# A two-way recurrence with alternating update banks, and an output stage whose first tiles are prepared before it begins

## Chip, cores and metric

The kernel runs on one core of a Trainium2 chip. Its time is the device time of one execution in microseconds (us). Engines are TensorE (PE; its weight loads are PEld), VectorE (DVE), ScalarE (ACT), GpSimd (POOL) and SyncE (SP), which here issues most of the DMAs. The kernel before took 3592.77 us, the median of three runs (3590.75 to 3596.95).

## The reference, cut to what matters

The model has two layers over 2048 latent tokens and 256 context tokens of width 1024. The first layer is attention and a Fourier mixer; the second is an mLSTM, a linear recurrence with a matrix as its state, run forward and backward. The change lies in the second layer, in the recurrence over the latent tokens and in what follows it. Per chunk of 128 tokens, per head (4 heads of 256) and per direction:

```
s   = (q @ k.T) * d_w
num = s @ v + inter_w * (q @ c_mat)
den = sum(s) + inter_w * (q @ n_vec)
out = num / max(|den|, exp(-m_t))
c_new = decay * c_mat + (k * w).T @ v          # the state update
n_new = decay * n_vec + sum(k * w)
```

and after it, per tile of 128 tokens:

```
y = sigmoid(o) * (h_forward + h_backward) * silu(z)     # the gate product was prepared earlier
x = layer_norm(ALPHA * x + g * (y @ w_out)) * gain + bias
```

The state that the last chunks leave is not used by anything.

## The kernel before, in words

**The recurrence (`mlstm`, from L3109).** The chunks of the context, 16 units of update alone, come first. Then come 128 units, numbered u = 0 to 127: eight turns (v) of two chunks (p), two directions (d) and four heads (hh). Four units with the same v, p, d are a group. Forward chunks go up, backward chunks down, so in the first four turns each pair of token tile and head is met for the first time: its key is transposed, the scores are computed and kept in `held`. In the later half (u from 64) the scores come from `held`, and a unit has less work:

- TensorE: `outputs(u)`, the product of weights `sw` and values (L3357, into `pin`) and of query and state (L3362, into `pst`); then `update` (L3322), two products of key and weighted values `vw` into one pair of banks, `pup`.
- ScalarE: the decay `dw` (L3232), the copy of the state's product `inter` (L3239), and the quotient `h` (L3247).
- VectorE: the weights `sw` (L3287), the sum `total` (L3295), the denominator and its reciprocal (L3299, L3301) and the state's update (L3278), which reads `pup`.
- GpSimd: the weighted values `vw` (L3186, a ring of three), the sum of bound and mask once per group (L3180), a low part of the output weights once per turn (L2621), and the store of a finished group of `h` (L3192), the last one too.

The order on each engine is written out by hand; engines meet through semaphores. In the later half update n waits until the state update n-1 has read `pup`. In the first half the banks `tps` hold the transposed keys; later they are free. `pin` and `pst` already alternate between two banks there.

At the recurrence's end GpSimd waits for all its stores, and the block ends on all engines. Then the output stage (`mixer_out`, layer 1, from L2853) starts its own block.

**The output stage.** 16 tiles of 128 tokens, in order 0 to 15. Per tile n: SP loads the two directions' `h` and the gate (L2906, L2907; 512 KB each) and the residual (L2912); GpSimd sums the directions (L2983); VectorE multiplies by the gate into `mo_y` (L3048); TensorE transposes (L3098, 8 of them); ScalarE takes the high part (L2954) and VectorE the low part (L3052); TensorE multiplies, 48 products of 512 columns (L319 to L321); then VectorE, GpSimd and again VectorE normalise, GpSimd adds the bias and SP stores (L2923). Loads are double buffered: the load of n+2 waits for VectorE's product of tile n. TensorE takes the transposes of n+1 ahead of the products of n. On GpSimd, in order: sum of n+2, then the deviation and bias of n-1. The first two and last two tiles are written out, those between run in a loop of two tiles (`over_turns`).

Of the kernel before, what the change touches and what calls it, by code (L numbers as in the profile page):

```python
# [1872 lines left out]

def tile(fn, count, n, p, v, step):

    q = (p + step) % 2
    w = v + (p + step - q) // 2
    if not isinstance(n, int) or 0 <= n + step < count:
        fn(n + step, q, w)
# [776 lines left out]

def fourier(nc, m, a, s, keep, out_weights, four, early, mixer):
# [193 lines left out]
def mixer_out(nc, m, a, s, keep, layer, out, out_weights, following=None, four=None, early=None):  # L2851
# [7 lines left out]
    NIN = 2 if L0 else 3  # L2859
    ins = early.ins if L0 else m.sb(tag + "in", [P, 2, NIN, D])  # L2860
    x = m.sb(tag + "x", [P, 2, D])
    y = ins[:, :, 0, :] if L0 else m.sb(tag + "y", [P, 2, D])
    y_hi, y_lo = m.sb(tag + "y_hi", [P, 2, KD, P], F32R), m.sb(tag + "y_lo", [P, 2, KD, P], F32R)
    gate = m.sb(tag + "gate", [P, 2 if L0 else 1, D])
    gain, beta = m.sb(tag + "gain", [P, D]), m.sb(tag + "beta", [P, D])
    r = m.sb(tag + "r", [P, D])
# [7 lines left out]
    if L0:  # L2874
        m.sems += early.sems
    in_ld, x_ld, y_done, x_used = early.in_ld if L0 else m.sem(tag + "in_ld", 2), m.sem(tag + "x_ld", 2), m.sem(tag + "y_done", 2), m.sem(tag + "x_used", 2)
    tr_done, hi_done, lo_done = m.sem(tag + "tr"), m.sem(tag + "hi"), m.sem(tag + "lo")
    mm_done, chain, var_done, rstd_done = m.sem(tag + "mm"), m.sem(tag + "chain"), m.sem(tag + "var"), m.sem(tag + "rstd_d")
    nrm_done, fin_done, stored, ready, h_sum = m.sem(tag + "nrm"), m.sem(tag + "fin"), m.sem(tag + "stored", 2), m.sem(tag + "ready"), m.sem(tag + "hsum")
# [4 lines left out]
    first = lambda n: isinstance(n, int) and n == 0  # L2884
    with m.block() as block:  # L2885

        @block.sync
        def _(sp):
# [6 lines left out]
            def inputs(n, p, v):  # L2895

                if not L0:
                    sp.wait_ge(y_done[p], v)
                else:
                    sp.wait_ge(lo_done, n - 1)  # L2900
                rows = bass.ds((n + t0) * P, P)
                if L0:
                    early.load(sp, p, rows)
                else:
                    for d in range(2):
                        sp.dma_start(ins[:, p, d, :], s["h"][d, bass.ds(n * P, P), :]).then_inc(in_ld[p], 16)  # L2906
                    sp.dma_start(ins[:, p, 2, :], s["proj1"][rows, C1_GATE:]).then_inc(in_ld[p], 16)  # L2907

            def residual(n, p, v):

                sp.wait_ge(x_used[p], v)
                sp.dma_start(x[:, p, :], x_src[bass.ds((n + t0) * P, P), :]).then_inc(x_ld[p], 16)  # L2912

            def before():
                if not L0:
                    inputs(0, 0, 0)
                    inputs(1, 1, 0)
                constants()

            def store(n, p, v):  # L2920

                sp.wait_ge(fin_done, n + 1)
                sp.dma_start(out[bass.ds(n * P, P), :], fin[:, p, :]).then_inc(stored[p], 16)  # L2923
# [18 lines left out]
            over_turns(sp, N, before, body, after)  # L2942

        @block.scalar
        def _(act):
            def high_part(n, p, v):
# [7 lines left out]
                nc.scalar.activation(y_hi[:, p], columns(p), ACT.Copy).then_inc(hi_done, 1)  # L2954

            def before():
                high_part(0, 0, 0)
# [4 lines left out]
            over_turns(act, N, before, body)  # L2962
# [4 lines left out]
        def _(pool):  # L2967
# [11 lines left out]
            def gated(n, p, v):  # L2979
                if not L0:  # L2980

                    pool.wait_ge(in_ld[p], 48 * v + 48)
                    nc.gpsimd.tensor_tensor(ins[:, p, 0, :], ins[:, p, 0, :], ins[:, p, 1, :], ALU.add).then_inc(h_sum, 1)  # L2983

            def before():
                gated(0, 0, 0)
                gated(1, 1, 0)

            def body(n, p, v):
                tile(gated, N, n, p, v, 2)  # L2990
# [6 lines left out]
            over_turns(pool, N, before, body, lambda: post(N - 1, 1, N // 2 - 1))  # L2997

        @block.vector
        def _(dve):  # L3000
# [32 lines left out]
            def gated(n, p, v):  # L3033
# [8 lines left out]
                dve.wait_ge(in_ld[p], 48 * v + 48)  # L3042
                if not (isinstance(n, int) and n < 2):

                    dve.wait_ge(tr_done, n - 1)
                if not L0:
                    dve.wait_ge(h_sum, n + 1)
# [467 lines left out]
```

## Time and profile before

| | us |
|---|---|
| median of three runs | 3592.77 |
| the profiled execution | 3590.2 |
| its span, first to last instruction | 3588.4 |
| recurrence, first half of the latent units, ends at about | 3201 |
| recurrence ends (last state update starts) | 3361.5 |
| first product of the output stage | 3386.4 |
| last product of the output stage begins | 3574.3 |

Over the span TensorE is busy 94%, VectorE 66%, GpSimd 50% and ScalarE 38%. The times in the rows are us from the start of the span. A row of the timeline gives start, duration, engine, line, operation, written and read tile, and in brackets how long the engine stood idle before it and whom it waited for. TensorE's matmul of fp32 operands shows as two records (passes) each. The clock column is the granted TensorE clock as a share of the full one.

### The profile page before, as it was taken

Reading aid. Unit: us, or ns where it says so; the run is one execution under the profiler, and the core shown is the slowest. Engines: PE = TensorE matmul, PEld = TensorE weight load, DVE = VectorE, ACT = ScalarE, POOL = GpSimd, SP = SyncE. Lnnn points to the kernel's source line nnn. Section 1 sums busy time; section 2 is a strip of 40 time slices with the busy share of each in tenths; the row PEclk is TensorE's granted clock in tenths of the full one; section 3 lists DMA queues with packets and bytes.
Section 4 is the critical chain, followed back from the end, with each engine's and each line's share of the span. In section 5 each row is a group of like instructions: output and inputs, shape, how many; then the busy total and the mean of one; then the engine's idle time right before and its main releaser. Section 6 shows DMA issues by size and latency. Waiting matters only on the chain. (4 is left out here: it accounts for less than half of the span.)

```text
span 3588.4 us, 49705 instructions
## 1 busy us (share of the span) xinstructions
PE 3368.0 (94%) x16176; PEld 2479.7 (69%) x16176; DVE 2363.6 (66%) x3529; ACT 1358.4 (38%) x2274; POOL 1776.7 (50%) x1214
## 2 busy tenths in 40 slices
PE   7999997799999999999889799799999998999798
PEld 5788885455555555555478699687878786877587
DVE  4666544778877777777767654466565645777566
ACT  3433335444444444444420133234343423654200
POOL 1033213477777777777634334322566313444354
PEclk8999998899999999999999999999999999999899
DMA  5335545411111111111245455565545446777563
GB/s 205 112 111 140 139 144 173 163 33 36 36 36 35 36 36 35 36 36 35 94 153 185 160 171 179 194 200 157 170 137 171 157 154 205 221 223 240 188 228 135
DMA packets 358834, 475.36 MB, mean 132 GB/s; under 512 B 57933, under 2 KB 212445, under 8 KB 358513
## 3 DMA queue, kind: packets, MB, share of 16 engines
q1 hardware_dynamic: 300592, 358.80, 32.0%
q10 hardware_dynamic: 51600, 94.16, 8.5%
q0 software_dynamic: 6448, 19.94, 1.4%
q8 instruction: 107, 1.75, 0.2%
q14 instruction: 87, 0.70, 0.1%
HBM read 337.32 MB, written 135.36 MB: 132 GB/s over the span
## 5 line engine op out<-in xcount | busy, mean ns | idle before, releaser
L2410 DVE TENSOR_REDUCE al_mx<-al_sx 128x1 f32<-128x512 f32 (+1 forms) x960 | 559.1, 631 | 201.8 <-PE al_sx L2513 192.1
L2330 ACT ACTIVATE al_e<-al_st 128x1024 f32<-128x1024 f32 x432 | 443.2, 1027 | 535.4 <-PE al_st L2528 535.3
L2379 POOL TENSOR_TENSOR al_acc_p<-al_acc_p,al_e 128x1024 f32<-128x1024 f32 x188 | 455.7, 2424 | 19.8 <-POOL al_acc_p L2379 0.9
L319 PE MATMUL pb_acc<-p_whi,pb_r_hi 128*128 128x512 f32 x952 | 375.7, 395 | 34.4 <-DVE pb_r_lo L1765 23.7
L2537 PE MATMUL al_acc<-al_e,vres 128*64 128x512 f32 x1728 | 402.5, 601 | 0.0
L321 PE MATMUL pb_acc<-p_whi,pb_r_lo 128*128 128x512 f32 x952 | 372.8, 392 | 0.0
L320 PE MATMUL pb_acc<-p_wlo,pb_r_hi 128*128 128x512 f32 x952 | 372.5, 391 | 0.0
L2527 PE MATMUL al_st<-al_qa,kres 128*128 128x512 f32 x864 | 346.4, 401 | 3.8 <-issue 3.2
L2528 PE MATMUL al_st<-al_qb,kres 128*128 128x512 f32 x864 | 341.1, 395 | 0.0
L1765 DVE TENSOR_TENSOR pb_r_lo<-pb_stg,pb_r_hi 128x512 fp32r<-128x512 f32 x238 | 218.2, 918 | 168.5 <-ACT pb_r_hi L1665 164.5
L2513 PE MATMUL al_sx<-kres,al_qx 128*128 128x512 f32 (+1 forms) x960 | 310.4, 396 | 9.6 <-DVE al_mx L2410 7.5
L2513 PEld LDWEIGHTS al_sx<-kres,al_qx 128*128 128x128 f32 x960 | 170.6, 189 | 171.3 <-issue 114.9
L2373 POOL TENSOR_TENSOR al_acc_p<-al_e 128x1024 f32<-128x1024 f32 x48 | 160.8, 3351 | 223.6 <-ACT al_e L2330 223.6
L2537 PEld LDWEIGHTS al_acc<-al_e,vres 128*64 128x64 f32 x1728 | 111.2, 136 | 211.5 <-issue 195.6
L1665 ACT ACTIVATE pb_r_hi<-pb_stg 128x512 fp32r<-128x512 f32 x238 | 149.4, 628 | 269.8 <-PE pb_acc L321 252.2
L319 PEld LDWEIGHTS pb_acc<-p_whi,pb_r_hi 128*128 128x128 f32 x952 | 179.6, 189 | 79.3 <-DVE pb_r_lo L1765 30.1
L319 PE MATMUL mo_acc<-ow_whi,mo_y_hi 128*128 128x512 f32 x544 | 214.8, 395 | 4.9 <-DVE mo_y_lo L3052 4.9
L321 PE MATMUL mo_acc<-ow_whi,mo_y_lo 128*128 128x512 f32 x544 | 213.0, 391 | 0.0
L320 PE MATMUL mo_acc<-ow_wlo,mo_y_hi 128*128 128x512 f32 x544 | 212.8, 391 | 0.0
L2527 PEld LDWEIGHTS al_st<-al_qa,kres 128*128 128x128 f32 x864 | 162.9, 188 | 70.8 <-issue 29.0
L973 DVE TENSOR_TENSOR pj_h_lo<-pj_hall,pj_h_hi 128x1024 fp32r<-128x1024 f32 x90 | 116.2, 1308 | 138.4 <-ACT pj_h_hi L841 138.4
L321 PEld LDWEIGHTS pb_acc<-p_whi,pb_r_lo 128*128 128x128 f32 x952 | 179.4, 188 | 39.5
(340 smaller groups left out, 7413.2 us busy)
## 6 DMA issues: line engine op xcount, KB each, us to landing
pb_stg<-s_hsum ACTq DMA_DIRECT2D x238, 256.0 KB, 2.7
s_proj<-pb_out SPq DMA_DIRECT2D x72, 256.0 KB, 3.2
p_wst<-in_w1s ACTq DMA_DIRECT2D x18, 1024.0 KB, 5.4
ml_k<-s_proj SPq DMA_DIRECT2D x36, 512.0 KB, 4.4
ml_v<-s_proj SPq DMA_DIRECT2D x36, 512.0 KB, 8.9
hm_w<-in_ada_w SPq DMA_DIRECT2D x16, 1024.0 KB, 7.8
ml_qt<-s_qt SPq DMA_DIRECT2D x32, 512.0 KB, 6.4
s_h<-ml_h POOLq DMA_DIRECT2D x32, 512.0 KB, 8.3
```

The source lines that it names most:

```text
L319: nc.tensor.matmul(out, s_hi, m_hi, start=start, stop=False)
L320: nc.tensor.matmul(out, s_hi, m_lo, start=False, stop=False)
L321: return nc.tensor.matmul(out, s_lo, m_hi, start=False, stop=stop)
L1765: V.tensor_tensor(r_lo[:, g % RING], stg[:, g % NSTG], r_hi[:, g % RING].bitcast(F32), ALU.subtract).then_inc(lo_done, 1)
L2330: nc.scalar.activation(e[:, pair(p, j), :, :], st[(NP * p + j) % 2][:, :, 0:W], ACT.Exp).then_inc(e_done, 1)
L2373: nc.gpsimd.tensor_tensor(acc_p[:], e[:, pair(p, 2)], e[:, pair(p, 5)], ALU.add).then_inc(add_p, 1)
L2379: nc.gpsimd.tensor_tensor(acc_p[:], acc_p[:], e[:, pair(p, j)], ALU.add).then_inc(add_p, 1)
L2410: V.tensor_reduce(mx[:, x:x + 1], slots[x % NSX][:, 0:spans[x % NS][1]], AX.X, ALU.max).then_inc(sx_max, 1)
L2513: mm(slots[x % NSX][:, 0:width], qx[:, p, i * P:(i + 1) * P], kres[:, g, lo:lo + width], start=True, stop=True).then_inc(sx_mm, 1)
L2527: mm(dst[:, t, 0:W], kres[:, g, keys], qa[:, p, :], start=True, stop=False)
L2528: y = mm(dst[:, t, 0:W], kres[:, NKV + g, keys], qb[:, p, :], start=False, stop=True)
L2537: y = mm(acc[t * HD:(t + 1) * HD, 0:W], vres[:, 2 * j + t, g, :], e[:, pair(p, j), t, :], start=(j == 0), stop=(j == NP - 1))
```

## The change

It does five things:

1. In the later half of the latent units (from update 81, counting the 16 of the context), updates alternate between `pup` and `tps`; update n waits for the state update n-2.
2. The last eight units' updates are left out (weighted values, products, state updates): nothing reads that state.
3. In their place the last turn prepares the output stage: SP loads the first two tiles' inputs once enough of `held`, whose memory they share, has been read; GpSimd sums the directions at units 120 and 124; VectorE multiplies by the gate after units 124 and 126; after the last unit TensorE transposes the first tile, ScalarE and VectorE form its high and low parts. The tile order becomes 7 to 15, then 0 to 6, so that the first tiles' rows are stored by then.
4. The last store of `h` is issued by SP, and nothing waits for it until its tile is loaded.
5. The output stage runs written out, without a loop; the gate product is formed in place, so the load of n+2 waits for the transposes of n; the constants are loaded first.

```diff
+class SecondMixerInputs:
+    TILES = [*range(LT // 2 - 1, LT), *range(LT // 2 - 1)]
+    HRING = 3
...
+        with ExitStack() as shared:
+            self.held = right("ml_held", [P, LT, MH, P], shared)
+        self.r = right("mo1_r", [P, D], self.stack)
+        self.ins = right("mo1_in", [P, 2, 3, D], self.stack)
+        self.y_lo = right("mo1_y_lo0", [P, KD, P], self.stack, F32R)
+        self.y_hi = right("mo1_y_hi0", [P, KD, P], self.stack, F32R)
...
+    def load(self, sp, n):
+        t, p = self.TILES[n], n % 2
+        self.group_stored(sp, 2 * t)
+        self.group_stored(sp, 2 * (LT - 1 - t) + 1)
+        for d in range(2):
+            sp.dma_start(self.ins[:, p, d, :], self.s["h"][d, t * P:(t + 1) * P, :]).then_inc(self.in_ld[p], 16)
+        rows = slice((t + CT) * P, (t + CT + 1) * P)
+        sp.dma_start(self.ins[:, p, 2, :], self.s["proj1"][rows, C1_GATE:]).then_inc(self.in_ld[p], 16)
+    def both(self, eng, n):
+        p = n % 2
+        eng.wait_ge(self.in_ld[p], 48 * (n // 2) + 48)
+        eng.tensor_tensor(self.ins[:, p, 0, :], self.ins[:, p, 0, :], self.ins[:, p, 1, :], ALU.add).then_inc(self.h_sum, 1)
+    def gated(self, eng, n):
+        p = n % 2
+        eng.wait_ge(self.h_sum, n + 1)
+        eng.tensor_tensor(self.ins[:, p, 0, :], self.ins[:, p, 0, :], self.ins[:, p, 2, :], ALU.mult).then_inc(self.y_done[p], 1)
...
@@ mixer_out, layer 1 @@
             def inputs(n, p, v):
                 if not L0:
-                    sp.wait_ge(y_done[p], v)
+                    sp.wait_ge(tr_done, n - 1)
+                    early.load(sp, n)
...
-            over_turns(pe, N, lambda: turned(0, 0, 0), body)
+            over_tiles(pe, N, lambda: None, body)
...
@@ mlstm @@
-    up = lambda n: tps if n < NC and n % 2 else pup
+    SECOND = NC + NU // 2 + 1
+    up = lambda n: tps if (n < NC or n >= SECOND) and n % 2 else pup
+    UPDATED = NC + NU - 2 * MH
...
@@ mlstm, SP @@
+            sp.wait_ge(sw_done, NU - 4 * MH)
+            mixer.load(sp, 0)
+            mixer.load(sp, 1)
+            sp.wait_ge(h_done, NU)
+            sp.dma_start(s["h"][1, 0:P, :], h[:, (2 * LT - 1) % RING, :]).then_inc(mixer.h_last, 16)
...
@@ mlstm, GpSimd @@
-                weighted(NC + u, p, d, hh, c, 32 + 64 * (v + 1))
+                if NC + u < UPDATED:
+                    weighted(NC + u, p, d, hh, c, 32 + 64 * (v + 1))
+                elif u == NU - 2 * MH:
+                    mixer.both(nc.gpsimd, 0)
+                elif u == NU - MH:
+                    mixer.both(nc.gpsimd, 1)
...
-            store(len(groups) - 1)
-            for i in range(RING):
-                pool.wait_ge(stored[i], 16 * len(groups[i::RING]))
...
@@ mlstm, ScalarE @@
             from_state(NU - 1)
+            act.wait_ge(mixer.tr_done, 1)
+            nc.scalar.activation(mixer.y_hi[:], tps[:].rearrange("p a (k n) -> p (a k) n", n=P), ACT.Copy).then_inc(mixer.hi_done, 1)
             quotient(NU - 2)
...
@@ mlstm, VectorE @@
+                if u in (NU - MH, NU - 2):
+                    mixer.gated(V, (u - NU + MH) // 2)
             outputs(NU - 1)
-            update(NC + NU - 1, *units[NU - 1][2:])
+            dve.wait_ge(mixer.hi_done, 1)
+            V.tensor_tensor(mixer.y_lo[:], tps[:].rearrange("p a (k n) -> p (a k) n", n=P), mixer.y_hi[:].bitcast(F32), ALU.subtract).then_inc(mixer.lo_done, 1)
...
@@ mlstm, TensorE @@
                 pe.wait_ge(vw_done, n + 1)
                 if n >= 2:
-                    pe.wait_ge(up_done, n - 1 if n <= NC else n)
+                    pe.wait_ge(up_done, n if NC < n < SECOND else n - 1)
+                if n in (SECOND, SECOND + 1):
+                    pe.wait_ge(tr_out, before[NU])
...
             outputs(NU - 1)
-            update(NC + NU - 1, *units[NU - 1][1:4])
+            pe.wait_ge(mixer.y_done[0], 1)
+            pe.wait_ge(up_done, UPDATED)
+            for k in range(KD):
+                tr = nc.tensor.transpose(tps[:, k // 4, (k % 4) * P:(k % 4 + 1) * P], mixer.ins[:, 0, 0, k * P:(k + 1) * P], keep["ident"][:])
+            tr.then_inc(mixer.tr_done, 1)
```

## Rows read from the trace of the kernel before

**Rows 1.** stretches: us, busy PE, PEld, DVE, ACT, POOL, clock, DMA share, GB/s

```profile
3203.30:3342.00 138.70, 126.73 (x544) 99.56 (x543) 108.34 (x271) 67.32 (x166) 66.06 (x86) 1.00 0.75 237
3342.00:3361.50 19.50, 18.33 (x76) 13.35 (x75) 14.53 (x41) 8.55 (x21) 6.36 (x8) 1.00 0.14 55
...
3362.00:3386.40 24.40, 3.58 (x16) 3.19 (x17) 3.83 (x4) 1.15 (x2) 5.35 (x5) 0.55 0.75 283
...
3398.50:3574.50 176.00, 176.00 (x832) 146.41 (x830) 118.52 (x147) 14.40 (x14) 87.06 (x57) 1.00 0.50 183
```

**Rows 2.** the waits from 3190 to 3362: us in total, times, longest

```profile
PE ml_pup L3322 <- DVE ml_state L3278: 11.3, 24, 0.5
```

**Rows 3.** timeline of the last turn

```profile
3347.33 1.03 PE L3362 MATMUL ml_pst<-ml_state,ml_qt 128*128 128x258 f32 x4
3348.40 0.48 ACT L3239 ACTIVATE ml_inter<-ml_pst,cols 128x258 f32<-128x258 f32 x1 [1.22 <-PE ml_pst L3362]
3348.97 0.43 DVE L3295 TENSOR_TENSOR ml_total<-ml_pin,ml_inter 128x258 f32<-128x258 f32 x1 [0.64 <-issue]
3349.43 0.22 DVE L3299 SCALAR_TENSOR_TENSOR ml_den<-ml_total,cols 128x1 f32<-128x1 f32 x1
3349.52 0.62 POOL L3186 TENSOR_TENSOR ml_vw<-ml_v,cols 128x258 f32<-128x258 f32 x1 [1.70 <-PE ml_pup L3322]
3349.76 0.75 DVE L3278 SCALAR_TENSOR_TENSOR ml_state<-ml_state,dec,ml_pup 128x516 f32<-128x516 f32 x1
3350.43 0.28 DVE L3287 SCALAR_TENSOR_TENSOR ml_sw<-ml_held,ml_dw 128x128 f32<-128x128 f32 x1
3350.66 1.11 PE L3322 MATMUL ml_pup<-ml_vw,ml_k 128*128 128x258 f32 x4
3351.60 0.60 PE L3357 MATMUL ml_pin<-ml_v,ml_sw 128*128 128x258 f32 x2
3352.04 1.04 PE L3362 MATMUL ml_pst<-ml_state,ml_qt 128*128 128x258 f32 x4
```

**Rows 4.** timeline near 3300, two operations of VectorE

```profile
3300.20 0.58 DVE L3299 SCALAR_TENSOR_TENSOR ml_den<-ml_total,cols 128x1 f32<-128x1 f32 x1
3301.57 1.66 DVE L3287 SCALAR_TENSOR_TENSOR ml_sw<-ml_held,ml_dw 128x128 f32<-128x128 f32 x1
```

**Rows 5.** timeline from the last unit to the first product

```profile
3359.07 1.03 PE L3362 MATMUL ml_psc<-ml_state,ml_qt 128*128 128x258 f32 x4
...
3362.42 0.53 POOL L3192 DMA_DIRECT2D s_h<-ml_h  x1 [7.03 <-ACT ml_h L3247]
3368.46 0.82 SPq L2906 DMA_DIRECT2D mo_in<-s_h  x2
...
3375.59 2.33 POOL L2983 TENSOR_TENSOR mo_in<-mo_in 128x1024 f32<-128x1024 f32 x1 [6.51 <-DMA mo_in<-s_proj]
3378.03 1.22 DVE L3048 TENSOR_TENSOR mo_y<-mo_in 128x1024 f32<-128x1024 f32 x1 [15.78 <-POOL mo_in L2983]
...
3379.31 1.97 PE L3098 MATMUL mo_tp<-keep_ident,mo_y 128*128 128x128 f32 x8 [18.12 <-DVE mo_y L3048]
...
3386.41 0.78 PE L319 MATMUL mo_acc<-ow_whi,mo_y_hi 128*128 128x512 f32 x1
```

**Rows 6.** the DMA issues from 3362 to 3366: count, size, us to landing

```profile
s_h<-ml_h POOLq DMA_DIRECT2D x1, 512.0 KB, 2.9
```

**Rows 7.** chain that ended last, transposes of two tiles: start, us

```profile
3398.49 0.87 PE mo_tp L3098 x8
3410.30 0.87 PE mo_tp L3098 x8
```

**Rows 8.** timeline of the output stage, a sum and a load

```profile
3468.25 2.39 POOL L2983 TENSOR_TENSOR mo_in<-mo_in 128x1024 f32<-128x1024 f32 x1
3469.37 0.86 SPq L2906 DMA_DIRECT2D mo_in<-s_h  x2
```

**Rows 9.** the input tile of the output stage, its loads

```profile
DMA to landing us min/median/max: 3.6/5.1/8.4
```

More of the change, by code:

```diff
@@ L1871, in over_turns, with over_all @@
         after()
+def over_all(eng, count, before, body, after=None):
+    before()
+    for n in range(count):
+        body(n, n % 2, n // 2)
+    if after:
+        after()
 def tile(fn, count, n, p, v, step):
@@ L2897, in inputs @@
                 if not L0:
-                    sp.wait_ge(y_done[p], v)
+                    sp.wait_ge(tr_done, n - 1)
+                    early.load(sp, n)
                 else:
                     sp.wait_ge(lo_done, n - 1)
[L2901 to L2907, printed above, removed]
+                    early.load(sp, p, bass.ds((n + t0) * P, P))
             def residual(n, p, v):
                 sp.wait_ge(x_used[p], v)
-                sp.dma_start(x[:, p, :], x_src[bass.ds((n + t0) * P, P), :]).then_inc(x_ld[p], 16)
+                sp.dma_start(x[:, p, :], x_src[bass.ds(token(n), P), :]).then_inc(x_ld[p], 16)
             def before():
-                if not L0:
-                    inputs(0, 0, 0)
-                    inputs(1, 1, 0)
                 constants()
@@ L2940, in after @@
                     sp.wait_ge(stored[i], 16 * (N // 2))
-            over_turns(sp, N, before, body, after)
+            over_tiles(sp, N, before, body, after)
         @block.scalar
@@ L2978, in post @@
                 nc.gpsimd.tensor_tensor(fin[:, p, :], fin[:, p, :], beta[:], ALU.add).then_inc(fin_done, 1)
[L2979 to L2987, printed above, removed]
             def body(n, p, v):
-                tile(gated, N, n, p, v, 2)
+                if not L0 and n + 2 < N:
+                    early.both(nc.gpsimd, n + 2)
                 tile(post, N, n, p, v, -1)
@@ L2996, in _ @@
                 following.constants(pool)
[L2997 removed]
+            over_tiles(pool, N, lambda: None, body, lambda: post(N - 1, 1, N // 2 - 1))
         @block.vector
@@ L3074, in after @@
                 norm(N - 1, 1, N // 2 - 1)
-            over_turns(dve, N, before, body, after)
+            over_tiles(dve, N, before, body, after)
         @block.tensor
@@ L3115, in mlstm @@
     kt = m.sb("ml_kt", [P, 3, 2, P])
-    held = m.sb("ml_held", [P, LT, MH, P])
+    held = mixer.held
     dw, sw = m.sb("ml_dw", [P, 2, P]), m.sb("ml_sw", [P, 2, P])
@@ L3133, in mlstm @@
     zeroed = m.sem("ml_zeroed")
-    stored = [m.sem(f"ml_stored{i}") for i in range(RING)]
+    stored = mixer.h_stored
     TURNS, GROUP = LT // 2, 2 * MH
```

81 lines of the change are left out of this document (48 added, 33 removed).

## Prediction

> **What bounds the kernel now.** I read the table of stretches first [rows 1]. The recurrence's later half (units 66 to 119) takes 138.7 us, with TensorE busy 126.7 and VectorE 108.3; the last eight units take 19.5 us; then come 24.4 us in which TensorE is busy 3.6 at a mean clock of 0.55; then the second mixer, where TensorE is busy 176.0 of 176.0 us. So the change touches one stretch where TensorE is nearly the bound, one hole, and one stretch that is TensorE's alone.
>
> The waits of the recurrence name the first thing: TensorE waits for VectorE's state update before it may write the one update bank pair again, 11.3 us in 24 times from 3190 to 3362 [rows 2]. The timeline of the last turn shows why this is a loop and not a nuisance [rows 3]. Product with the state 3347.33, ScalarE's copy of it 1.07 us later, VectorE's sum 3348.97, denominator 3349.43, state update 3349.76, and only then the next unit's update product 3350.66, followed by the next product 3351.60 and the product with the state of two units on, 3352.04: 4.71 us for two units, 2.355 each. The last turn runs at that: (3361.5 - 3342.0)/8 = 2.44 with one stall in it. In the stretch before it a unit takes 138.7/54 = 2.57, because GpSimd gets in VectorE's way: the denominator, 0.22 us alone, took 0.58 where a GpSimd multiply (0.62 us) was under way, and the weights, 0.28 alone, took 1.66 beside GpSimd's subtraction over 128x1024 [rows 3, 4]; both read two operands from SBUF.
>
> The Trainium skill says this too (GPSIMD Engine Reference, Specifications): GpSimd shares its SBUF interfaces with VectorE and contends with VectorE instructions that have two SBUF inputs. The trace agrees (0.58 against 0.22). It speaks against the change: a bank more for TensorE leaves these stalls where they are. By it alone VectorE would set the pace; what that gives is the first rival below, worked out from rows.
>
> **Part 1: updates of the later half alternate between two bank pairs.** No instruction is added or removed. What goes is the wait of update n for the state update n-1; it now waits for n-2, done a whole unit before. What is late next:
> - TensorE: a unit has 10 passes of 258 columns (2 for the weighted values, 4 with the state, 4 for the update). Two passes stand 0.44 us apart (3351.60 to 3352.04), so 10 x 0.22 = 2.20 us.
> - VectorE, unblocked, by the starts of its operations: sum to denominator 0.46, on to the state update 0.33 (the reciprocal lies between), on to the weights 0.67, and these 0.28 + 0.1: 1.84 us. But GpSimd's multiply starts as soon as an update product is out (3349.52), and the denominator began only 0.09 before it. With TensorE not waiting, the update product starts some 0.06 us sooner behind the product with the state, and the denominator now meets the multiply in nearly every unit: it starts up to 0.4 us later. VectorE then needs 1.84 + 0.4 = 2.24 us, as much as TensorE.
> - The sequence that remains over two units, state product, copy, sum, denominator, reciprocal, state update, weights, next-but-one products, is 3350.71 - 3347.33 + 0.1 + 0.44 = 3.92 us without a stall, 1.96 a unit. It has 0.5 us to spare over two units at TensorE's pace, and a blocked denominator uses that up.
> So 2.24 us without the long GpSimd operations. These come on top: the bound's addition (once in 4 units, half as long as the subtraction) holds the weights some 0.4 us past their time, 0.1 a unit; the subtraction, once in 16, costs the 1.4 us by which the weights grew, 0.09 a unit. Sum 2.43 if none is absorbed, 2.24 if all is; since blocked operations overlap partly, I take 2.38. 54 x (2.57 - 2.38) = 10.3 us, taken as **-10**. Bounds: all absorbed and at TensorE's pace, 54 x (2.57 - 2.25) = -17; stalls fully additive, 54 x (2.57 - 2.51) = -3. A loss here I exclude: no instruction of the stretch gets a new wait, but for the crossing into the second bank pair, which the key transposes have left long before.
>
> **Part 2: the last eight units.** Removed: 8 state updates (0.75 us VectorE), their 8 x 4 passes (0.88 us TensorE) and 8 GpSimd multiplies. The sequence over two units then runs without the state update: 1.07 to the copy, 0.57 to the sum, 0.46 to the denominator, 0.41 to where the weights can start, 0.38 to the product, 0.44 to the product with the state, 3.3 us, 1.67 a unit, 13.4 for eight instead of 19.5. Added into it: two GpSimd sums of 128x1024 (2.35 us each, [rows 5]) and two VectorE products (1.22 each), in VectorE's order ahead of weights of units that TensorE waits for. The products cost 2 x 1.22 less the slack of their units, say 1.7. GpSimd now has two sums, a subtraction of that size and a bound addition of half of it, some 8 us of long operations, in 14 us; each holds a denominator or weights for about 1.1 us, and in a sequence without spare that counts in full, 4.4. 13.4 + 1.7 + 4.4 = 19.5: **nothing gained**, between -5 (stalls fall on free time) and +4 (each costs 2 us). The six loads behind the sums (3 MB) are issued by SP when unit 111 has its weights, behind the last group's own loads. In the hole the first three were in 7 us after the first issue (3368.46 to 3375.59), so six need 14 at most; here they have 8 units, some 18 us, until the first sum. Behind the waiting sum on GpSimd stand the last bound addition, wanted three units later, and a store.
>
> **Part 3: the hole between recurrence and mixer.** Now, from the last product with the state (3359.07) to the first product of the mixer (3386.41) it is 27.3 us: last update and quotient, GpSimd's store (3362.42, in 2.9 us later), the end of one block and the start of the next until 3368.46, loads until 3375.59, sum 2.35, product 1.24, transposes 1.98, high and low parts, and the second tile's product and transposes, as TensorE takes these ahead of its products [rows 5, 6]. After the change, from the same product as zero: transposes end at 2.0 (0.87 at the full clock, the mixer's own value, [rows 7]), ScalarE's high part and VectorE's low part, 1.0 and 1.2 (VectorE's product over as many elements took 1.22), to 4.3, the last quotients to 4.1, SP's store issued to 4.6. The store's landing is not waited for. Block change: 3368.46 - 3365.3 = 3.1 us, and up to 0.5 more until TensorE runs, taken as an estimate; so 8.2. Then the transposes of the second tile, 0.9 to 2.0 us by the clock: first product at 9.8. 27.3 - 9.8 = **-17.5**. Bounds: -19.5 (all short) and -14 (block change 2 us longer by one more engine late, clock low). That the first products behind the hole run slow is so before and after; I leave it.
>
> **Part 4: the mixer itself.** A tile takes 3410.30 - 3398.49 = 11.81 us, all TensorE, 48 passes and 8 transposes, unchanged. Changed is that the load of tile n+2 waits for tile n's transposes and not for its product on VectorE. In the trace a load was issued at 3469.37, held until then by the store ahead of it in SP's queue; the transposes of that tile end by 3398.49 + 0.87 + 6 x 11.81 = 3470.2 [rows 7, 8], 0.9 us later. A load lands 5.1 us after its issue (8.4 at most, [rows 9]), at 3475.4 to 3478.7, and GpSimd, in order, is ready for its sum only at 3468.25 + 11.8 = 3480. Cover 1.3 to 4.6 us: it costs nothing; past that cover each us costs up to 1 us a tile. At the block's start the three constants are now queued ahead of the third tile's load: six transfers, in the hole 7 us for the first three, so 14 us at most; I estimate 9, as the first bear the start-up. Then 2.4 and 1.2, while TensorE wants the tile at 12.4: **+0.5**, from 0 to +3. The written-out loop: the Trainium skill (Runtime: NRT & Kernel Launch, Instruction fetch mechanics) says that taken branches break the sequential prefetch, so that writing out saves fetch stalls. Here tiles 2 to 13 ran in a loop with every tile at 11.81 and no idle TensorE. By the rule the mixer would gain, by the rows nothing; I take nothing.
>
> **Sum.** -10 + 0 - 17.5 + 0.5 = -27. The profiled execution took 3590.2 us, so 3563.2; the three runs have their median 2.6 above it, and I write 3564.
>
> **Rivals.**
> - *VectorE becomes the bound* and takes back the second bank pair: -3 in part 1, +3 in part 2, -16 in part 3, +0.5 in part 4, 3576. For it: 1.84 us and 0.62 for the multiply, with the longer operations shared out, make over 2.57 if they excluded each other wholly. Against: the state update, with an operand in PSUM, ran unstretched beside them.
> - *The stalls vanish in the freed slack*: -17, -4, -18, 0, 3552. For it: the last turn is at 2.35 with GpSimd's multiply in each unit. Against: that hangs on 0.09 us.
> - *The inputs' gate bounds the mixer* (the slower side): transposes of n, load, GpSimd sum of n+2, and behind it in GpSimd's order the reciprocal deviation of n-1, which VectorE's normalisation and next product sum wait for. It decides once a load takes over 11.8 + 4.3 - 0.9 - 2.4 = 12.8 us (4.3 an estimate for the two products, statistics and their waits on VectorE, three and a half operations of 1.22). At 16 us it costs 3.2 x 14 = 45: 3609. Against: 5.1 median, 8.4 the longest [rows 9].
> - *The preparation doesn't shorten the hole*, because the first tiles' loads come late and hold GpSimd, VectorE and so the last units by some 10 us: -10 + 10 - 17 + 0.5, 3575.
>
> **How the numbers follow.** Forecast 0.60, VectorE bound 0.17, stalls vanish 0.09, late loads 0.07, gate 0.05, 0.02 for others. The forecast's own terms reach from -41 to -10; all but the gate lie within 3549 to 3585, the range. About 0.2%, 7 us, is what a measurement of this kernel tells from no change. Faster needs less than 3585.6: 0.89; same 0.06; slower 0.05, the gate.
>
> **What would show it.** Right: no wait of an update product for the state; units of about 2.4 us between 3203 and 3330; denominators of 0.6 us in most units; last eight units 17 to 21 us; first mixer product about 10 us behind the last product with the state; 11.81 us a tile. Wrong: units still at 2.55 (rival one) or at 2.25 (rival two); a GpSimd wait for loads in the last turn; TensorE idle between mixer tiles.

## The result and the profile after

The changed kernel takes 3568.55 us (median of 5 runs, 3561.72 to 3576.26), the kernel before 3592.77 (5 runs, 3590.67 to 3601.63): a ratio of 0.9929, with the 95% interval 0.9908 to 0.9951. Forecast were 3564 us and a range from 3549 to 3585.

The profiled execution of the changed kernel has a span of 3566.8 us against 3588.4. The five executions of the changed kernel differ by up to 15 us, and part of such a difference lies ahead of the recurrence: its first sum stands at 3014.1 us before and at 3017.6 after, with the same operations ahead of it. So in what follows I compare stretches within a trace. From VectorE's first sum of the latent units to TensorE's last product it is 560.2 us before and 534.1 after: **26.1 us less**. What lies behind the last product takes 1.0 us more: 26.1 - 3.4 - 1.0 = 21.7, the difference of the spans (21.6) to rounding.

The table of stretches of the changed kernel, answering to [rows 1]. Columns: stretch, us, busy us with count for PE, PEld, DVE, ACT and POOL, granted clock, DMA share, GB/s. They are units 66 to 119, the last eight units, the hole, the first products up to the third tile's transposes, and the later tiles:

```profile
3208.20:3330.50 122.30, 119.61 (x531) 97.52 (x531) 110.80 (x266) 67.08 (x164) 61.34 (x81) 1.00 0.89 281
3330.50:3354.50 24.00, 15.92 (x57) 11.87 (x56) 16.70 (x34) 9.05 (x22) 9.35 (x6) 0.79 0.25 101
3354.50:3358.20 3.70, 1.06 (x10) 0.85 (x9) 2.03 (x4) 1.82 (x3) 0.13 (x2) 1.00 0.20 82
3358.20:3374.00 15.80, 13.04 (x52) 10.10 (x50) 2.51 (x3) 1.02 (x1) 2.35 (x1) 0.89 0.99 352
3386.00:3550.00 164.00, 164.00 (x769) 135.32 (x767) 110.27 (x137) 13.37 (x13) 81.22 (x54) 1.00 0.52 192
```

TensorE is now busy 119.6 of 122.3 us in the first, 16 of 24 in the second, where its clock is 0.79, and the hole of 24 us has become 3.7. But in the fourth, which took 12 us before, it is busy for only 13.0 of 15.8.

The same in five differences, with the marks read from both timelines (VectorE's sum of units 66, 119 and 127, first product, third tile's transposes, last product):

| stretch | before | after | change | forecast |
|---|---|---|---|---|
| units 66 to 119, 53 steps | 136.1 (2.567 each) | 122.3 (2.308 each) | -13.7 | -10 |
| last eight units | 19.8 | 24.0 | +4.2 | 0 |
| last sum to first product | 25.7 | 3.7 | -22.0 | -17.5 |
| first product to third tile's transposes | 11.9 | 15.7 | +3.8 | +0.5 |
| from there to the last product | 175.9 | 177.6 | +1.7 | 0 |

The waits from 3190 to 3354 of the changed kernel, answering to [rows 2] (us in total, times, longest). TensorE's wait for the state update is not among them; what is left on its side is the wait for the weights:

```profile
PEld ml_psc L3411 <- DVE ml_sw L3335: 10.1, 6, 2.6
PEld ml_pin L3411 <- DVE ml_sw L3335: 9.7, 15, 3.6
PE ml_psc L3411 <- DVE ml_sw L3335: 7.7, 6, 2.2
```

A piece of its timeline, answering to [rows 3, 4] (start, us, engine, line, what). The denominator begins 0.05 us behind GpSimd's multiply and takes 0.58; yet the next update product follows the product with the state by 0.87:

```profile
3282.65 0.62 POOL L3230 TENSOR_TENSOR ml_vw<-ml_v,cols 128x258 f32<-128x258 f32 x1 [1.56 <-PE ml_pup L3376]
3282.70 0.58 DVE L3347 SCALAR_TENSOR_TENSOR ml_den<-ml_total,cols 128x1 f32<-128x1 f32 x1
3282.78 1.03 PE L3416 MATMUL ml_psc<-ml_state,ml_qt 128*128 128x258 f32 x4
...
3283.65 1.03 PE L3376 MATMUL ml_tp<-ml_vw,ml_k 128*128 128x258 f32 x4
```

And the last turn, where GpSimd's sum stands in VectorE's way. A denominator of 0.22 us takes 1.90, the weights 2.91, and TensorE, idle 2.84 us, then runs the product with the state in 1.93 instead of 1.03:

```profile
3330.47 2.34 POOL L2704 TENSOR_TENSOR mo_in<-mo_in 128x1024 f32<-128x1024 f32 x1 [4.96 <-DMA mo_in<-s_proj]
3330.93 1.90 DVE L3347 SCALAR_TENSOR_TENSOR ml_den<-ml_total,cols 128x1 f32<-128x1 f32 x1
...
3336.36 0.57 POOL L3236 DMA_DIRECT2D s_h<-ml_h  x1
3336.55 2.91 DVE L3335 SCALAR_TENSOR_TENSOR ml_sw<-ml_held,ml_dw 128x128 f32<-128x128 f32 x1
3336.95 2.35 POOL L2704 TENSOR_TENSOR mo_in<-mo_in 128x1024 f32<-128x1024 f32 x1
3339.51 1.23 PE L3411 MATMUL ml_pin<-ml_v,ml_sw 128*128 128x258 f32 x2 [2.84 <-DVE ml_sw L3335]
3340.53 1.93 PE L3416 MATMUL ml_pst<-ml_state,ml_qt 128*128 128x258 f32 x4
```

The hole, answering to [rows 5, 6]: last product with the state, prepared transposes, low part, SP's store, first issue of the next block, second tile's transposes, first product. From store to next issue 0.72 us:

```profile
3352.88 1.03 PE L3416 MATMUL ml_psc<-ml_state,ml_qt 128*128 128x258 f32 x4
...
3353.75 1.03 PE L3434 MATMUL ml_tp<-keep_ident,mo_in 128*128 128x128 f32 x8
...
3355.88 1.23 DVE L3363 TENSOR_TENSOR mo_y_lo<-ml_tp,mo_y_hi 128x1024 fp32r<-128x1024 f32 x1 [0.49 <-ACT mo_y_hi L3311]
3356.66 0.32 SPq L3214 DMA_DIRECT2D s_h<-ml_h  x1
3357.38 0.32 SPq L2948 DMA_DIRECT2D mo_gate<-s_gates  x1
3357.43 1.06 PE L3135 MATMUL mo_tp<-keep_ident,mo_in 128*128 128x128 f32 x8 [2.64 <-PEq L3185]
...
3358.25 0.48 PE L319 MATMUL mo_acc<-ow_whi,mo_y_hi 128*128 128x512 f32 x1
```

What followed it is on the chain that ended last (start, us, what): the last transfer of the third tile's load, issued behind the three constants, lands 9.92 us after its own issue and 12.8 us after the block's first, and then come GpSimd's sum, VectorE's product and the transposes. The further transposes answer to [rows 7]: 11.77 and 12.07 us apart by turns.

```profile
3360.26 9.92 DMA mo_in<-s_proj
3370.33 2.36 POOL mo_in L2704
3372.71 1.24 DVE mo_in L2709
3373.99 1.09 PE mo_tp L3135 x8
...
3409.84 0.87 PE mo_tp L3135 x8
3421.91 0.87 PE mo_tp L3135 x8
3433.68 0.87 PE mo_tp L3135 x8
```

### The profile page after: what moved, and what is told of

Its sections match the earlier page's. It is cut to its first block and busy times, and to the rows that moved or that the text cites. A ratio compares the mean times of both kernels' runs of the same rounds, so it can differ in the third digit from the quotient of the medians.

```text
span 3566.8 us, 49291 instructions
## 1 busy us (share of the span) xinstructions
PE 3367.9 (94%) x16144; PEld 2481.1 (70%) x16144; DVE 2367.9 (66%) x3521; ACT 1359.8 (38%) x2274; POOL 1772.2 (50%) x1205
## 5 line engine op out<-in xcount | busy, mean ns | idle before, releaser
L2388 POOL TENSOR_TENSOR al_acc_p<-al_acc_p,al_e 128x1024 f32<-128x1024 f32 x188 | 455.7, 2424 | 19.8 <-POOL al_acc_p L2388 0.9
L319 PE MATMUL pb_acc<-p_whi,pb_r_hi 128*128 128x512 f32 x952 | 376.9, 396 | 31.7 <-DVE pb_r_lo L1765 22.4
```

Of the source, the lines that this page charges most:

```text
L319: nc.tensor.matmul(out, s_hi, m_hi, start=start, stop=False)
L2388: nc.gpsimd.tensor_tensor(acc_p[:], acc_p[:], e[:, pair(p, j)], ALU.add).then_inc(add_p, 1)
```

## Experiments

"Part" below is the time from the first sum of the latent units to the last product: 560.2 us before, 534.1 after.

**The parts apart.** First the second bank pair alone, on the kernel before:

```diff
-    up = lambda n: tps if n < NC and n % 2 else pup
+    SECOND = NC + NU // 2 + 1
+    up = lambda n: tps if (n < NC or n >= SECOND) and n % 2 else pup
-                    pe.wait_ge(up_done, n - 1 if n <= NC else n)
+                    pe.wait_ge(up_done, n if NC < n < SECOND else n - 1)
+                if n in (SECOND, SECOND + 1):
+                    pe.wait_ge(tr_out, before[NU])
```

> The kernel before with the second bank pair alone. If the loop through VectorE's state update was what held units 66 to 119 at 2.57 us, they take 2.31 here as in the changed kernel, the last eight 2.2 instead of 2.48 (18 us less 2), and the whole kernel is some 15 us faster, with the hole of 27 us unchanged. Rival: the shorter units of the changed kernel come from the stores and memory placement changed with it; then units stay near 2.5 and the gain is under 5 us.

Then the changed kernel with these lines undone:

> The changed kernel with one bank pair for the latent updates. If the parts add up, units 66 to 119 return to 2.57 us and it is 12 to 14 us slower than the changed kernel, so some 10 us faster than the kernel before. Rival: slack that the last turn's preparation needs comes from the second bank pair; then the last eight units take more than the changed kernel's 24 us as well, and little is left of the gain.

Alone it took 3578.17 us against 3596.55 for the kernel before on the same chip (ratio 0.9955, 0.9940 to 0.9969), with units of 2.312 us, last eight of 2.33, the hole at 26.0, and a part of 546.0, 14.2 us less. Without it the rest took 3576.53 (0.9950, 0.9936 to 0.9965), units of 2.586, last eight of 2.39, and a part of 546.0, 14.1 less. The two sum to 28.3 us, against the 26.1 that they bring together. Both expectations hold for units 66 to 119; the second one's part is 11.9 us longer than the changed kernel's. Its rival, that the last eight units take over 24 us without the second bank pair, did not come; they took 19.2, 4.9 less. This is taken up with the last turn. The table of stretches of the kernel with the banks alone (units 66 to 119, last eight, hole) shows what the last eight units cost without preparation, 18.7 us at a full clock, their updates included:

```profile
3202.90:3325.30 122.40, 119.69 (x531) 97.28 (x530) 111.72 (x265) 67.16 (x164) 63.78 (x83) 1.00 0.86 266
3325.30:3344.00 18.70, 17.87 (x81) 14.71 (x80) 16.26 (x41) 8.85 (x23) 7.08 (x9) 1.00 0.14 58
3344.00:3370.00 26.00, 3.87 (x19) 3.23 (x17) 5.02 (x7) 1.80 (x3) 5.35 (x5) 0.55 0.71 273
```

So the loop was the bound, and its removal is worth 14 us by itself. This trace also shows what TensorE alone takes: GpSimd's last addition of bound and mask and its last subtraction are over at 3328.5, and the last six steps from one of VectorE's sums to the next, with only multiplies and one store's issue beside them on GpSimd, take 2.17 or 2.18 us each.

**Is it VectorE's hold that sets the new pace?**

```diff
-                k.did(V.scalar_tensor_tensor(dn[:, 0:1], x[:, 0:1], cols[:, d, 3, hh, c:c + 1], x[:, 1:2], ALU.max, ALU.max))
+                k.did(V.tensor_scalar(dn[:, 0:1], x[:, 0:1], cols[:, d, 3, hh, c:c + 1], x[:, 1:2], ALU.max, ALU.max))
```

> The changed kernel with VectorE's denominator written as an operation with one tensor and two per-partition scalars, instead of two tensors in SBUF and a scalar. Theory: the two-tensor form is held by GpSimd's multiply in 47 of 53 units (0.58 us instead of 0.22) and that sets the pace with TensorE; then the denominator takes 0.2 us throughout, units 66 to 119 take 2.2 us or a little more, 4 to 6 us less in all, and the last eight units lose their two 1.9 us denominators, some 3 us. Rival: TensorE alone sets 2.31; the denominator gets shorter and the units stay within 0.02 us. A third way: the one-tensor form is held as well, nothing changes.

The denominator's rows (ns min/median/max, first and last start), first of the changed kernel, then of this one:

```profile
L3347 DVE SCALAR_TENSOR_TENSOR ml_den<-ml_total,cols x53: 218/582/594, 3208.6 to 3328.8; 128x1 f32<-128x1 f32 x53
```

```profile
L3347 DVE TENSOR_SCALAR ml_den<-ml_total,cols x45: 271/273/274, 3215.2 to 3317.4; 128x1 f32<-128x1 f32 x45
```

No denominator is held any more (273 ns is the median of all 128 in the trace too, 274 the longest), and the units take 2.308 us as before the edit. The rival holds: these holds do not set the pace. In the first half, where a unit has more work, the same edit took 63 units from 183.3 to 181.4 us, and the last eight units took 21.9 instead of 24.0. The whole: 3567.28 us, ratio 0.9910 (0.9878 to 0.9942), not to be told from the changed kernel's.

**The third tile's load.**

```diff
             def before():
+                if not L0:
+                    inputs(2, 0, 1)
                 constants()
...
-                tile(inputs, N, n, p, v, 2)
+                if L0 or n:
+                    tile(inputs, N, n, p, v, 2)
```

> The changed kernel with the third tile's inputs queued ahead of the three constants. Theory: TensorE's idle time between the first and second tile's products (15.7 us from first product to the third tile's transposes instead of 11.9) is the wait for that load behind the constants; then that stretch falls to 12 to 12.5 us, 3 to 3.8 less, and the constants still come in time for the first sum, 12 us in. Rival: the transfers are limited by their sum; then the constants are late instead and VectorE's first sum starts 2 to 3 us late, which TensorE would feel only from the third tile.

```profile
3370.40:3383.20 12.80, 12.80 (x51) 10.22 (x49) 2.45 (x2) 1.02 (x1) 2.39 (x1) 0.87 1.01 368
```

12.8 us from the first product to the third tile's transposes, TensorE busy throughout: 2.9 of the 3.8 us are back. The other 0.9 goes with the clock, 0.87 here and 0.91 over the same stretch before. Its part is 530.4, 3.7 less than the changed kernel's; 3559.46 us, ratio 0.9896 (0.9873 to 0.9920), an interval that overlaps the changed kernel's.

**Does writing out the loop cost or bring anything?** The kernel before with its output stage's loop written out on all five engines, and nothing else of the change:

```diff
-    first = lambda n: isinstance(n, int) and n == 0
+    over_tiles = over_turns if L0 else over_all
...
-            over_turns(pe, N, lambda: turned(0, 0, 0), body)
+            over_tiles(pe, N, lambda: turned(0, 0, 0), body)
```

> The kernel before with its output stage written out, all else as it was. The rows say a tile was TensorE's alone at 11.81 us in the loop, so it stays between 11.75 and 11.85 in every tile. Rival: writing out has a price of its own, and the 12.07 us that every second tile takes in the changed kernel come from it; then tiles here reach 12.07 too. Rival by the fetch rule of the Trainium skill: tiles get faster than 11.8.

```profile
3433.68 0.87 PE mo_tp L3107 x8
3445.45 0.87 PE mo_tp L3107 x8
3457.22 0.87 PE mo_tp L3107 x8
```

11.77 us a tile (the first two of these steps 11.80 and 11.78), 0.04 less than in the loop. One run of 3601.38 us, inside the range of the kernel before on that chip (3588.95 to 3603.04). Writing out is not where the 12.07 us come from, and no gain worth the name.

**Where they might come from.** In the changed kernel the even tiles use the prepared high and low parts, at the right end of SBUF.

```diff
-        self.y_hi = right("mo1_y_hi0", [P, KD, P], self.stack, F32R)
+        self.y_hi = self.stack.enter_context(nc.sbuf_tensor("mo1_y_hi0", [P, KD, P], F32R))
```

> The changed kernel with the first high-part buffer (2 of 3 products of an even tile read it as their loaded operand) placed beside the other tiles' memory at the left end of SBUF, not at the right end. Theory: products whose loaded operand lies at the right end take 5 to 6 ns more, hence 12.07 us for an even tile and 11.77 for an odd one; then the even tiles fall to about 11.87. Rival: the place does not matter and even tiles stay at 12.07.

The chain's transposes stand at 3421.44, 3433.24 and 3445.30: 11.80 and 12.06 us (one run, 3568.14 us). The rival holds: the place of the high part doesn't matter. The low part's place was not tried, and the cause of this 1.7 us stays open.

**The block's change.** The changed kernel, with SP waiting for its last store:

```diff
             sp.dma_start(s["h"][1, 0:P, :], h[:, (2 * LT - 1) % RING, :]).then_inc(mixer.h_last, 16)
+            sp.wait_ge(mixer.h_last, 16)
```

> The changed kernel, but SP waits at the recurrence's end until the last store of h has landed. The prediction took the block's change itself as 3.1 us or more beside a landing of 2.9; the changed kernel passed from the store's issue to the next block's first issue in 0.7 us. If the landing as the waiting engine sees it is what the hole held, the gap from last sum of the recurrence to first product of the output stage grows here from 3.7 to 8 or 9 us. Rival: it grows by 2.9 us at most, to 6.6, and the block's change is cheap only because of something else in the change.

And the kernel before with its last store moved from GpSimd to SP, which waits for it:

```diff
+            last = len(units) // MH - 1
+            sp.wait_ge(h_done, NU)
+            sp.dma_start(s["h"][1, 0:P, :], h[:, last % RING, :]).then_inc(last_stored, 16)
+            sp.wait_ge(last_stored, 16)
...
-            store(len(groups) - 1)
             for i in range(RING):
-                pool.wait_ge(stored[i], 16 * len(groups[i::RING]))
+                pool.wait_ge(stored[i], 16 * len(groups[:-1][i::RING]))
```

> The kernel before with its last store of h issued by SP, which then waits for it to land, instead of GpSimd; nothing else changed. From that store's issue to the next block's first issue it was 6.0 us before and 3.0 us where SP issued and waited. Theory: the other 3 us hang on GpSimd issuing that store and waiting for it; then 3 us here, and the gap from the last sum to the first product falls from 25.7 to 22.5 or 23 us. Rival: they hang on something else in the order of the last turn or the block; then the gap stays at 25 us or more.

The timelines from the last store on: of the changed kernel with the wait, and of the kernel before with SP's store:

```profile
3362.71 0.32 SPq L3214 DMA_DIRECT2D s_h<-ml_h  x1
...
3365.72 0.33 SPq L2948 DMA_DIRECT2D mo_gate<-s_gates  x1
```

```profile
3363.27 0.36 SPq L3174 DMA_DIRECT2D s_h<-ml_h  x1
...
3366.32 0.81 SPq L2906 DMA_DIRECT2D mo_in<-s_h  x2
```

3.0 us in both, where it was 6.0 with GpSimd's store and wait [rows 5] and 0.7 with no wait. The store's time to landing (the last number, in us), the same in both of these traces:

```profile
s_h<-ml_h SPq DMA_DIRECT2D x1, 512.0 KB, 2.6
```

So from the landing to the next block's first issue 0.4 us passed here, and 3.1 where GpSimd had issued and waited (landing after 2.9, [rows 6]). The gap from the last sum to the first product grew from 3.7 to 6.4 us in the first, which is its rival, and fell from 25.7 to 22.4 in the second, which is its theory. (One run each, 3575.69 and 3587.66 us.) So the landing that is not waited for is worth 2.3 to 2.6 us, the change of issuer another 3.3 us, and the block's change itself costs at most 0.72. Whether GpSimd's issuing or its waiting costs the 3.3 us was not separated.

**The last turn.** The two sums moved from GpSimd to VectorE:

```diff
-                elif u == NU - 2 * MH:
-                    mixer.both(nc.gpsimd, 0)
-                elif u == NU - MH:
-                    mixer.both(nc.gpsimd, 1)
...
                 if u in (NU - MH, NU - 2):
+                    mixer.both(V, (u - NU + MH) // 2)
                     mixer.gated(V, (u - NU + MH) // 2)
```

> The changed kernel with the two sums of the directions in the last turn on VectorE, each just ahead of its product with the gate, instead of on GpSimd. Theory: the last eight units take 3.0 us each because GpSimd's 2.35 us sums hold VectorE's two-operand operations for 1.4 to 2.6 us and TensorE's clock falls meanwhile; with sums of 1.22 us in VectorE's own order they take 2.2 to 2.5 each, 4 to 6 us less in all. Rival: VectorE's own load of 2.44 us more costs the same as the holds, and the last eight units stay at 2.9 or more.

It took 21.1 us for the last eight units, 3.0 less, 2.6 each: more than the theory had, less than the rival. But units 66 to 119 took 0.9 us more, the hole 0.8 and the time behind the third tile's transposes 1.3, against 0.8 less just ahead of these, and the part is 533.4, only 0.7 less. The whole, 3570.40 us (0.9935, 0.9909 to 0.9961), tells no difference. Then, on the changed kernel, TensorE kept at work (the products of the last eight updates, from an old weighted value, into banks that nothing reads):

```diff
+            def unread(n, p, d, hh):
+                pe.wait_ge(up_done, min(n - 1, UPDATED))
+                for k in range(2):
+                    mm(up(n)[:, k, 0:VC], kb[:, d, p, hh * MD + k * P:hh * MD + (k + 1) * P], vw[:, 0, :], start=True, stop=True)
...
                     if NC + u - 1 < UPDATED:
                         update(NC + u - 1, *units[u - 1][1:4])
+                    else:
+                        unread(NC + u - 1, *units[u - 1][1:4])
```

> The changed kernel with TensorE still running the products of the last eight updates into the freed banks, which nothing reads (neither their weighted values nor their state updates are computed). Theory: the last turn is slow because TensorE, with less work and held up by VectorE, falls to half its clock for 3 to 8 us, and more work on TensorE gives it back; then the clock stays at 1.00 up to the block's end, the last eight units take 2.5 to 2.7 us (24.0 before this edit, 20 to 22 after), and the first products of the output stage may start at the full clock. Rival: the holds of VectorE alone make the last turn; then the added 0.87 us a unit on TensorE leaves it at 2.7 to 3.0 or lengthens it.

The last eight units' stretch in this kernel, and in the one with the high part moved, whose last turn is the changed kernel's to the letter:

```profile
3332.60:3354.30 21.70, 18.40 (x85) 14.81 (x84) 17.40 (x34) 9.00 (x22) 9.37 (x6) 1.00 0.27 110
```

```profile
3332.00:3353.40 21.40, 12.68 (x58) 9.52 (x56) 16.94 (x35) 9.08 (x22) 9.36 (x6) 1.00 0.30 120
```

With the products the clock stayed at 1.00 and the units took 21.7 us; the whole, 3570.21 us (0.9932, 0.9911 to 0.9952), tells no difference. But without them the same code took 24.0 us at a clock of 0.79 in one trace and 21.4 at 1.00 in another (23.2 at 0.93 and 22.6 at 0.92 in two more). So the clock's fall costs some 2.6 us where it happens (two single traces, in which other things may differ too; 1.8 of it are the two products with the state that took 1.93 us instead of 1.03), it doesn't happen in each execution, and one trace with the products can't show that they prevent it.

Nor is all of it a gain. In both of these traces with a full clock in the last turn, it fell behind the third tile's transposes instead, where it was 1.00 in the changed kernel's trace. That stretch, up to the fourth tile's transposes, took 11.9 us there, 13.4 with the high part moved and 13.5 with the unread products, at 0.87 in both:

```profile
3373.50:3387.00 13.50, 13.49 (x56) 11.30 (x57) 8.07 (x10) 1.02 (x1) 9.58 (x5) 0.87 0.64 230
```

In the three kernels that load the third tile first, where TensorE doesn't idle just ahead of this stretch, the clock was 1.00 in it.

The 21.4 at a full clock against the 18.7 of the kernel with the banks alone go with VectorE, busy 16.9 of 21.4 us, its held operations counted. How much the holds cost hangs on where they fall. The changed kernel with one bank pair prepares the same in its last turn and took 19.1 us for it, also at a full clock, with VectorE busy 14.6:

```profile
3342.30:3361.40 19.10, 13.18 (x59) 9.93 (x58) 14.57 (x35) 8.74 (x21) 5.78 (x4) 1.00 0.15 60
```

There the first sum began 3.7 us ahead of the last eight units, not with them, and the second held a denominator and no weights.

**All that helped, together:** the edits to the denominator, the third tile's load and the sums, as shown above, on the changed kernel; then the same with the unread products:

> The changed kernel with three edits tried singly before: the third tile's inputs ahead of the constants, the denominator with one tensor input, the two sums of the last turn on VectorE. If they add: 3 us less at the start of the output stage, and the last eight units at 2.5 us instead of 3.0, 4 us less; some 7 us faster than the changed kernel. Rival: TensorE's clock falls in the last turn all the same and takes the second part back; 3 us.

> The same three edits, with TensorE also running the products of the last eight updates unread. If idleness is what costs the clock, the last eight units take 2.3 to 2.5 us at a clock of 1.00, 2 us less than without these products, and this is the fastest version, near 3558 us. Rival: with VectorE as the bound of the last turn TensorE stalls all the same, its clock falls, and this is as slow as without them or slower by their time.

The last eight units of each (the second also from the first product to the third tile's transposes):

```profile
3321.50:3342.00 20.50, 13.78 (x55) 10.36 (x54) 13.75 (x37) 8.72 (x22) 2.96 (x3) 0.92 0.29 117
```

```profile
3324.20:3344.40 20.20, 17.94 (x86) 15.03 (x84) 13.72 (x37) 8.70 (x22) 2.92 (x3) 1.00 0.30 122
3348.10:3359.40 11.30, 11.30 (x52) 9.07 (x51) 2.45 (x2) 1.03 (x1) 2.39 (x1) 1.00 1.00 355
```

3557.03 us without them (ratio 0.9898, 0.9881 to 0.9915) and 3558.19 with them (0.9898, 0.9881 to 0.9915), against 3597.68 before: both ratios are 0.003 below the changed kernel's 0.9929, some 11 us, but the intervals overlap a little. In the parts it is 524.8 and 523.9 us against 534.1. The products were expected to take 2 us off the last eight units; they took off 0.3. In the second the clock is 1.00 from the last turn through the first products, which with the third tile's transposes take 11.3 us instead of 12.1; the added work has no price that can be seen and no gain that the medians show.

## Why the prediction was right, and where its terms were off

The forecast was right in sign, in size (27 us for these stretches, 26.1 measured) and in its two main mechanisms, the loop through one bank pair and the hole. That the sum comes so close is luck: its terms are off by -3.7, +4.2, -4.5, +3.3 and +1.7 us, and they cancel. In the medians 24.2 us went, where 3564 meant 28.8; by the prediction's own words, 3563.2 and 2.6 more, it would have been 3565.8.

- **Part 1** (-10, measured -13.7). The mechanism is shown by the banks alone and by their undoing. The denominator did meet GpSimd's multiply, as forecast: its median is 0.58 us. The step that failed is what followed from it: "VectorE then needs 2.24 us, as much as TensorE", with most of the long operations on top, to 2.38. With no denominator held the units stayed at 2.308, so this hold lies in VectorE's slack; and 2.308 is a little nearer to the 2.25 of the rival in which the stalls vanish than to the forecast. The bound is TensorE's 10 passes, which the timelines show at 0.87 + 0.44 + 0.87 = 2.18 us; the long subtraction costs 0.95 us once in 16 units (one step of 3.2 among steps of 2.2 and 2.3), 0.06 a unit, and what remains, 0.07, goes with the bound's addition: in its last six steps, behind the last such addition, the kernel with the banks alone took 2.17 or 2.18 each. An edit to the addition itself was not tried.
- **Part 2** (0, measured +4.2). The bound of +4 was just passed. The forecast was 13.4 + 1.7 + 4.4, the last for four holds of 1.1 us. In the trace that kept the full clock (21.4 us), GpSimd's long operations hold VectorE's four times too, for 6.5 us together; 13.4 + 1.7 + 6.5 = 21.6, so the holds are the mis-sized term, by 2 us, if each counts in full, as the prediction had it. The base bears this out: the last four units, behind the holds, took 8.9 us with two products of 1.2 in them, 1.6 each without, where the prediction had 1.67. The term missing from the sum is TensorE's clock: relieved of four of its ten passes a unit and held up, it fell to 0.79 on average over the stretch, 2.6 us by comparing traces.
- **Part 3** (-17.5, measured -22.0; the bound was -19.5). The step that failed is "Block change: 3368.46 - 3365.3 = 3.1 us". It is at most 0.72; the 3.1 belonged to GpSimd's issuing and waiting for a store, as the store by SP showed (6.0 to 3.0 us). The first product came 5.4 us behind the last product with the state, not 9.8. Of these 4.4 us this step is 2.8 (0.77 from the store's issue to TensorE, for 3.1 and the 0.5 added to it), the store's earlier issue 0.8, and the second tile's transposes 0.8, which took 0.8 us and not 1.6.
- **Part 4** (+0.5, with a bound of +3; measured +3.8 and +1.7). Named with the right cause, the constants queued ahead, and sized too small: the load was in 12.8 us behind the block's first issue, where the prediction estimated 9. The reordered queue gave back 2.9. The +1.7 are the tiles of 12.07 us, which no term foresaw. The gate of the transposes cost nothing: TensorE is busy 164 of 164 us in the later tiles. The loop written out took 11.77 us a tile against 11.81: neither a price nor a gain worth the name. The rule of the Trainium skill on taken branches (Runtime: NRT & Kernel Launch, Instruction fetch mechanics), by which it would gain, has no effect here that can be seen. By its words the stall comes only where the branch's target lies outside the stretch of code then at hand, a condition that the prediction left out; no run here shows on which side of it this loop lies.

Of the rivals none came true whole, and the gate did not appear. "VectorE becomes the bound" was wrong for the stretch; for the last turn it said +3, against +4.2, of which 1.6 stand at a full clock. Of the late loads, a sign that the prediction lists did appear: the six loads were issued from 3319.90 on, 10.6 us and not 18 ahead of the first sum, and GpSimd waited 5.0 us for them. It stood idle anyway, and the 10 us of that rival did not come. Two more of the signs of being wrong showed: the last eight units outside of 17 to 21 us, and TensorE idle once between tiles, 2.8 us ahead of the third tile's transposes.

## What to carry to other kernels

Two engines that share one buffer through a write and a read form a loop whose latency, not either engine's work, is the pace; look for a second buffer that has fallen free, and size the gain by the busier engine's own time, since holds on the other engine may lie in its slack. Work pulled ahead of a block's end is not free even where engines look idle: here it gave 22 us in the hole and took 8 to 10 back (the last 1.7 with no known cause), in held operations, in a lowered clock, and in a queue whose order had become wrong. After such a move ask again in which order the first transfers are wanted.

## What the runs showed of the hardware

- VectorE's one-element operation with two tensors in SBUF took 0.58 us (median) where GpSimd's multiply ran and, in the changed kernel, up to 1.90 beside a sum over 128x1024; the same as one tensor and two per-partition scalars took 271 to 274 ns in all 128 cases of its trace. In two pieces of timeline above the held operation ends when GpSimd's does: 3282.70 + 0.58 = 3283.28 beside 3282.65 + 0.62 = 3283.27, and 3330.93 + 1.90 = 3332.83 beside 3330.47 + 2.34 = 3332.81. The Trainium skill says this (SBUF — State Buffer, SBUF: two separate sides): the port pair that both engines share is held for a whole instruction by the one that began first, and an instruction of VectorE with two inputs in SBUF needs it when GpSimd's reads SBUF. These two agree: GpSimd's record begins first, by 0.05 and 0.46 us. The weights at 3336.55 do not show it so plainly: VectorE's record begins 0.40 us ahead of the sum's and still lasts until 3339.46, 0.16 behind its end. GpSimd was issuing a store just then (3336.36, 0.57 us); whether that holds the ports too, no run here shows. So the price of such a collision is what is left of GpSimd's operation, for which part 2 had taken 1.1 us, about half of a sum's length.
- From a store's issue to the next block's first issue: 6.0 us where GpSimd issued and waited for it, 3.0 where SP did, 0.7 where nobody waited. The store itself was in after 2.9 and 2.6 us in the first two.
- The same code in the last turn ran at a mean granted clock of 0.79 in one execution and 1.00 in another, 24.0 and 21.4 us. In the second the clock was 0.87 later, behind the third tile's transposes, where the first had 1.00: 13.4 and 11.9 us.
- Tiles that differ only in which of two pairs of buffers they use took 11.77 and 12.07 us, throughout and in each trace of the changed layout; moving one of the two buffers to the other end of SBUF changed nothing.
